# Linear attention: three of the four value and gate blocks projected wholly by fp32r parts, and the value copies moved behind the next exponentials

**Trace summary.** How to read it: one execution, slowest core, us unless ns; L and a number is a source line. 1 busy time by engine, 2 the same in 40 slices (tenths; PEclk the granted TensorE clock), 3 DMA queues, 4 the chain that set the end, 5 groups by cost and what they waited for, 6 DMA issues and landing times.

```text
span 1675.2 us, 20235 instructions
## 1 busy us (share of the span) xinstructions
PE 1331.6 (79%) x8270; PEld 860.3 (51%) x8270; DVE 662.2 (40%) x1097; ACT 445.4 (27%) x724; POOL 41.6 (2%) x52
## 2 busy tenths in 40 slices
PE   9999664375476899993754745559999999999997
PEld 8786121121121486851211211116888889888886
DVE  5664000000010379630000000004877677887767
ACT  4452000000000255520000000003444455654443
POOL 2000000000000103000000000000000000000000
PEclk9999888688788999997987877979999999999999
DMA  9778999999999954799999999999655763075650
GB/s 361 217 291 335 432 429 430 431 430 429 430 431 428 397 204 169 310 371 428 432 429 430 431 430 429 430 427 398 220 175 199 252 201 126 1 251 176 200 200 25
DMA packets 130565, 536.81 MB, mean 320 GB/s; under 512 B 8148, under 2 KB 71892, under 8 KB 102716
## 3 DMA queue, kind: packets, MB, share of 16 engines
q1 hardware_dynamic: 126480, 530.08, 79.2%
q10 hardware_dynamic: 2380, 2.31, 0.9%
q0 software_dynamic: 1632, 3.38, 0.6%
HBM read 533.12 MB, written 2.62 MB: 320 GB/s over the span
## 4 chain that ended last, share of the span: by engine, by line
PE 57%; DMA 37%; DVE 3%; ACT 1%; issue 1%; SPq 0%; DVEq 0%; ACTq 0%
PE bank L943 12%; DMA arena<-in_moe_w_down 10%; PE bank L2266 9%; DMA xT_pair<-in_moe_w_up 9%; PE bank L2304 7%; PE bank L1488 5%; DMA moe_slots<-in_moe_w_down 5%; PE bank L1532 5%; PE bank L2270 5%; DMA ring<-in_moe_w_up 5%; DMA ring<-in_moe_w_down 5%; DMA moe_slots<-in_moe_w_up 4%; PE bank L1815 2%; PE bank L580 2%; PE bank L1828 1%; PE bank L1471 1%
## 5 line engine op out<-in xcount | busy, mean ns | idle before, releaser
L1488 PE MATMUL bank<-ring,arena 128*32 128x512 f32 x960 | 210.7, 700 | 73.4 <-DMA arena<-in_moe_w_up 37.3
L859 DVE TENSOR_TENSOR w_lo<-ring,w_hi 128x1024 fp32r<-128x1024 f32 x149 | 180.6, 1221 | 81.4 <-ACT w_hi L854 80.9
L1532 PE MATMUL bank<-ring,arena 128*32 128x512 f32 x496 | 143.5, 697 | 56.0 <-DMA moe_slots<-in_moe_w_down 23.9
L854 ACT ACTIVATE w_hi<-ring 128x1024 fp32r<-128x1024 f32 x149 | 156.5, 1057 | 83.7 <-PE bank L943 37.8
L2266 PE MATMUL bank<-xT_parts,w_hi 128*128 128x512 f32 x496 | 177.1, 399 | 0.0
L1651 DVE TENSOR_TENSOR arena<-arena,bank 64x512 f32<-64x512 f32 x32 | 22.1, 691 | 383.1 <-ACT arena L1591 383.1
L1488 PE MATMUL bank<-moe_slots,arena 128*32 128x512 f32 x352 | 109.9, 780 | 57.3 <-DMA ring<-in_moe_w_up 31.1
L2270 PE MATMUL bank<-xT_parts,w_lo 128*128 128x256 f32 x496 | 139.0, 280 | 0.0
L1591 ACT ACTIVATE arena<-bank 64x512 f32<-64x512 f32 x32 | 18.8, 588 | 393.2 <-PE bank L1488 393.2
L1488 PEld LDWEIGHTS bank<-ring,arena 128*32 128x32 f32 x960 | 47.9, 125 | 146.5 <-issue 137.2
L1488 PE MATMUL bank<-arena 128*32 128x512 f32 x488 | 101.5, 690 | 25.7 <-DMA ring<-in_moe_w_up 15.3
(11 more groups left out here) (362 smaller groups left out, 2521.4 us busy)
## 6 DMA issues: line engine op xcount, KB each, us to landing
ring<-in_moe_w_up SPq DMA_DIRECT2D x24, 2048.0 KB, 38.8
ring<-in_moe_w_down SPq DMA_DIRECT2D x22, 2048.0 KB, 40.0
ring<-in_moe_w_gate SPq DMA_DIRECT2D x20, 2048.0 KB, 40.0
moe_slots<-in_moe_w_gate SPq DMA_DIRECT2D x18, 2048.0 KB, 36.9
arena<-in_moe_w_up SPq DMA_DIRECT2D x14, 2048.0 KB, 38.3
arena<-in_moe_w_gate SPq DMA_DIRECT2D x12, 2048.0 KB, 38.8
ring<-in_w_gate SPq DMA_DIRECT2D x22, 1024.0 KB, 5.2
ring<-in_w_up SPq DMA_DIRECT2D x22, 1024.0 KB, 5.2
```

What stands on the lines that cost most here:

```text
L854: nc.scalar.activation(dst, raw, ACT.Copy).then_inc(hi_ready, 1)
L859: nc.vector.tensor_tensor(lo, raw, hi.bitcast(F32), ALU.subtract).then_inc(split_ready, 1)
L1488: last = nc.tensor.matmul(ps[B_GU[j % 2]][32 * c:32 * c + 32, :], xin[:, j, k, :], w, start=(k == 0), stop=(k == KD - 1), tile_position=(0 ...
L1532: last = nc.tensor.matmul(ps[B_DN[c]][32 * j:32 * j + 32, :], hT[:, j // 2, at:at + CAP], slot_row(ud[j], f % 2)[:, c * HALF:(c + 1) * HAL ...
```

**Starting point.**

| | us |
|---|---|
| median of 3 runs (lowest to highest) | 1676.7 (1676.17 to 1676.99) |
| the profiled execution's own time | 1677.27 |
| its span in the profile | 1675.2 |
| TensorE busy over the span | 1331.6 (79%) |
| VectorE busy | 662.2 (40%) |
| ScalarE busy | 445.4 (27%) |
| 611 to 670 us (levels): TensorE / VectorE / ScalarE busy, of 59.0 | 58.81 / 47.77 / 30.11 |
| DMA share there | 0.36 |

**Computes.**

```python
def gla_mixer(x, w_in, gate_w, gate_b, norm_g, w_out):
    ...
    z = x @ w_in
    q, k, v, r, glr = jnp.split(z, [qk, 2 * qk, 2 * qk + D_MODEL, 2 * qk + 2 * D_MODEL], axis=-1)
    ...
    o_fwd = gla_chunked(q, k, v, loga[:, :, 0])
    o_bwd = flip_seq(gla_chunked(flip_seq(q), flip_seq(k), flip_seq(v), flip_seq(loga[:, :, 1])))
    o = head_norm(o_fwd + o_bwd, norm_g).astype(x.dtype)
    return (jax.nn.silu(r) * o) @ w_out
```

**Patch.** Blocks 0, 1 and 3 are projected by parts in all rows (`both_tiles`: chunk by chunk, both token tiles); block 2 stays half plain. That makes 30 chunks to split instead of 24; the output projection's chunks become 22 to 29. The raw weight of a block projected by parts is released at its second chunk's first matmul. The three split buffers go round in order to the end. On ScalarE the copies of block m to SBUF move behind the exponentials of the next level, and the splits are distributed over the levels anew.

```diff
-        gla_mix = Mixer(gla_u[0:4] + gla_u[5:12:2] + gla_u[12:16], 2, chunk0["gla"],
-                        {17: 0, 18: 2, 19: 1, 20: 0, 21: 2, 22: 1, 23: 0})
+        gla_mix = Mixer(gla_u[0:8] + gla_u[9:16], 2, chunk0["gla"],
+                        {c: (GLA_CHUNKS - 1 - c) % 3 for c in range(11, GLA_CHUNKS)})
+        HALF_FIRST = (8, 12, 16, 18)
+        WHOLE_SPLIT = (0, 1, 3)
...
+            def both_tiles(m, n):
+
+                c = HALF_FIRST[m] + n
+                pe.wait_ge(split_ready, gla_mix.at + c + 1)
+                for i in range(NT):
+                    for k in (2 * n, 2 * n + 1):
+                        for p, (wp, xp) in enumerate(PARTS):
+                            last = nc.tensor.matmul(ps[V_BANKS[2 * m + i]][:, :], (xT_hi3, xT_lo3)[xp][:, k, i * P:(i + 1) * P],
+                                                    split_buffer(wp, gla_mix.buffer(c))[:, k % 2 * HALF:(k % 2 + 1) * HALF],
+                                                    start=(k == p == 0), stop=(k == KD - 1 and p == 2))
+                            if n % 2 and i == p == 0 and k == 2 * n:
+                                last.then_inc(unit_done, 1)
+                last.then_inc(chunk_done, 1)
+
             def project(n, parts=range(2)):
                 m, i = n // 2, n % 2
...
-                if m == 3:
-                    pe.wait_ge(gv_ready, i + 1)
+                if n == 6:
+                    pe.wait_ge(gv_ready, 2)
+                if m in WHOLE_SPLIT:
+                    for part in parts:
+                        both_tiles(m, 2 * i + part)
+                    return
...
+            def value_rows(m):
+
+                if m in WHOLE_SPLIT:
+                    act.wait_ge(chunk_done, gla_mix.done(HALF_FIRST[m] + 3))
+                else:
+                    act.wait_ge(unit_done, gla_u[5 + 2 * m].done_at())
+                for i in range(NT):
...
@@ gla_scalar, after the exponentials of level n
-                elif n <= 5:
-                    hi(act, 10 + n)
-                if n > BLOCK_LEVEL:
-                    block_merge(n - 1)
-                if n == len(LEVELS) - 1:
-                    hi(act, 16, 17)
-                    block_merge(n)
-                if n % 2:
-                    m = n // 2
...
+                elif n == 1:
+                    hi(act, 11, 12, 13)
+                elif n == 2:
+                    value_rows(0)
+                    hi(act, 14)
+                elif n == 3:
+                    hi(act, 15, 16)
+                elif n == 4:
+                    value_rows(1)
+                    hi(act, 17)
+                elif n == 5:
+                    hi(act, 18, 19)
+                elif n == 6:
+                    block_merge(5)
+                    hi(act, 20, 21)
+                else:
+                    block_merge(6)
+                    value_rows(2)
+                    block_merge(7)
+                    value_rows(3)
+                    hi(act, 22, 23)
...
@@ gla_vector
-            lo(dve, 9, 10)
+            lo(dve, 9, 10, 11)
             dve.wait_ge(diag_psum, 1)
...
-                if n < 5:
-                    lo(dve, 11 + n)
-            lo(dve, 16, 17)
+                if n < 6:
+                    lo(dve, *((12, 13), (14,), (15, 16), (17,), (18, 19), (20, 21))[n])
+            lo(dve, 22, 23)
```

More of the change, by code:

```diff
@@ L828, in zT_vector @@
                                         ALU.subtract).then_inc(xlo_ready, 1)
-        MIX_CHUNKS, GLA_CHUNKS, FFN_CHUNKS = 32, 24, 3 * NF
+        MIX_CHUNKS, GLA_CHUNKS, FFN_CHUNKS = 32, 30, 3 * NF
         chunk0, chunks = {}, 0
@@ L960, in token_chunk @@
                 self.products(pe, c, [(ps[banks[i]][:, :], slice(k2 * HALF, (k2 + 1) * HALF),
-                                       (slice(None), c % 4 * 2 + k2, slice(i * P, (i + 1) * P)),
-                                       not onto and c % 4 * 2 + k2 == 0, c % 4 * 2 + k2 == KD - 1, False)
+                                       (slice(None), (c - self.count) % 4 * 2 + k2, slice(i * P, (i + 1) * P)),
+                                       not onto and (c - self.count) % 4 * 2 + k2 == 0, (c - self.count) % 4 * 2 + k2 == KD - 1,
+                                       False)
                                       for i in tiles for k2 in range(2)], operand, more=tiles == (0,))
@@ L1688, in wait_slot @@
                 elif u.slot == 10:
-                    sp.wait_ge(chunk_done, (ml_mix.done(29), gla_mix.done(21))[m])
+                    sp.wait_ge(chunk_done, (ml_mix.done(29), gla_mix.done(27))[m])
                 elif u.slot in SPLIT_SLOTS:
@@ L1822, in split_rows @@
                 m, i = n // 2, n % 2
-                for c in (8 + 2 * m, 9 + 2 * m):
+                for c in (HALF_FIRST[m], HALF_FIRST[m] + 1):
                     pe.wait_ge(split_ready, gla_mix.at + c + 1)
@@ L1949, in block_merge @@
                     ins.then_inc(lv_done, 1)
+            def value_rows(m):
[4 more added lines that the diff above has]
+                for i in range(NT):
+                    src = ps[V_BANKS[2 * m + i]][:, :]
+                    if m < 2:
+                        nc.scalar.activation(gl_v[:, i, m * HALF:(m + 1) * HALF], src, ACT.Copy).then_inc(gv_ready, 1)
+                    else:
+                        nc.scalar.activation(gl_r[:, i, (m - 2) * HALF:(m - 1) * HALF], src, ACT.Silu).then_inc(gr_ready, 1)
             key_rows(0)
@@ L1981, in gla_scalar @@
             head_scale(act, 1, 1)
-            hi(act, 18)
+            hi(act, 24)
             zT_scalar(act, 1, 1, xT3, lambda k: mix_cols[:, 8 + k:9 + k])
-            hi(act, *range(19, 24))
+            hi(act, *range(25, 30))
         def gla_vector(dve, link):
@@ L2071, in gla_vector @@
             zT_vector(dve, 1, 0, xT3)
-            lo(dve, 18)
+            lo(dve, 24)
             zT_vector(dve, 1, 1, xT3)
-            lo(dve, *range(19, 24))
+            lo(dve, *range(25, 30))
         def gla_gpsimd(pool):
```

**Estimate beforehand.** TensorE, never resting, was taken to bound linear attention: 2.8 us saved less a 3.8 us wait, then 1.4 and 0.5 regained, about 0.9 lost to late splits. Net nothing to 1 us: 1676.0 us, range 1672.8 to 1678.3.

**Effect.** Change in run time: +0.28%.

| | before | after |
|---|---|---|
| median of 8 runs (lowest to highest), us | 1676.53 (1676.04 to 1677.13) | 1681.33 (1680.1 to 1683.01) |
| profiled execution: own time / span, us | 1677.27 / 1675.2 | 1681.0 / 1679.0 |
| TensorE / VectorE / ScalarE busy, us | 1331.6 / 662.2 / 445.4 | 1339.0 / 670.5 / 448.9 |

The changed kernel takes 1.0028 of the time of before, 95% interval 1.0019 to 1.0037: slower, by 3.2 to 6.2 us.

A forecast was written before the change was run, and what follows sets the result against it.

The forecast's parts named there:

- what is saved: Linear attention on TensorE: six half projections turned wholly to parts, 2.73 us instead of 3.44 each, save 4.2 us in all.
- the wait for chunk 15: Second value block: VectorE finishes chunk 15 at 639.7 us, TensorE wants it at 635.9, so TensorE waits 3.8 us.
- The sum: VectorE from about 617.5 us: 1.3 diagonal, 5.2 query products, 10.9 merges with arguments, 4.8 low parts, ending at 639.7.
- level 3 comes 1.0 us late: TensorE's level 3 products: the 3.8 us wait exceeds the 2.8 us saved until there, so they start 1.0 us late.
- from there to the weighted values: After level 3: the last block gives 1.4 us, vanished small waits 0.5; weighted values start some 0.9 us earlier than before.
- the end of the levels: Splits of chunks 22 and 23 behind the last gate's Silu: low parts end near 679.3, delaying head statistics about 0.9 us.
- that it lasts: After linear attention: gains should last, as expert weights stream at 430 GB/s with DMA full and start after this stage.
- the copies: Value copies on ScalarE: moving them closes VectorE's 3.64 us gap, but puts two low parts into the first and third steps.
- the slower case: Query products at their longest throughout and TensorE's wait back in later steps: some 4 us more, 1681 us; slower 0.10.

**Why the prediction was wrong.**

It forecast 1676.0 us, no change to speak of (range 1672.8 to 1678.3); measured were 1681.3.

**Right: what is saved.** Six half projections by parts instead of plain were to give 0.71 us each, 4.2 in all, at 2.73 us for twelve matmuls by parts against 3.44 plain. In the changed kernel such twelve last 2.75 us at full clock.

**Right in kind, short in size: the wait for chunk 15.** Chunk 15, the last of the second value block, was to be late at TensorE by 3.8 us, because VectorE could not make its low part sooner; it was late by 5.04. The sum charged VectorE 5.2 us for three query products, room for GpSimd's interference beside one of them at less than its full length. They took 1.22, 1.22 and 3.36, together 5.8, and the first subtraction behind the second of them waited for GpSimd too (1.65 us for 0.68). The profile before already had the longer product, in a step where VectorE came to it without a gap:

```profile
635.86 3.35 DVE L2027 TENSOR_TENSOR arena<-arena 128x1024 f32<-128x1024 f32 x1
```

The 2.54 us that the prediction read stood behind the gap of 3.64 us that the change closes. So GpSimd's interference is not an extra of one instruction: when VectorE has no gaps, some instruction of nearly every level stands behind the key product, for up to 2.2 us. With that product cut to a quarter the kernel took 1677.9 us, level with before.

**The step that failed: "level 3 comes 1.0 us late".** It came 5.0 us late:

```profile
641.43 1.78 PE bank L1865 x16
```

is its start before, and after it is 646.44. About 1.2 of the 4.0 us missing are the longer wait, and 2.3 are a thing the prediction did not have at all: behind the idle 5.04 us the granted clock was mostly at 1.2 GHz (0.56 on average), and chunk 15's twelve matmuls took 5.08 us instead of 2.75. The rest are some tenths of waits and of shift before. With 20 small matmuls in the wait the clock stayed at 2.4 GHz, the twelve took 3.02, and the kernel came from 1.0028 of before to 1.0016 (the intervals overlap; the twelve matmuls carry the reading). An idle wait of TensorE was priced by its length only.

**Right: from there to the weighted values.** The last block and a small wait that goes were to give back 1.9 us; the weighted values start 3.3 us later than before, so 1.7 of the 5.0 came back.

**Right: the end of the levels.** The low parts of chunks 22 and 23 stand behind the last gate's Silu and were to delay the head statistics by 0.9 us. Weighted values and statistics before:

```profile
675.62 7.07 PE L1884 MATMUL bank<-arena 128*128 128x256 f32 x32
679.28 1.43 DVE L2062 BATCH_NORM_STATS2 stats<-bank 128x6 f32<-128x256 f32 x4 [6.34 <-PE bank L1884]
```

and after:

```profile
678.92 7.07 PE L1905 MATMUL bank<-arena 128*128 128x256 f32 x32
683.46 1.42 DVE L2101 BATCH_NORM_STATS2 stats<-bank 128x6 f32<-128x256 f32 x4
```

The first start 3.3 us later than before, the second 4.2, so 0.9 more. This was read from the trace, not tried by itself.

**Right, with the sign turned: that it lasts.** What is gained in this stage was to last; what is lost there lasts as well. The first expert starts 4.03 us late and the profiled spans differ by 3.8.

**Not priced: the copies.** Of these the prediction said that moving them closes VectorE's gap. It does, and with the copies moved alone the kernel took 1676.33 us, 0.9995 of before: no difference.

**Luck: the figure of the slower case.** The prediction named 1681 us, with a chance of 0.10 for any slower outcome, for the case that the query products ran at their longest throughout and TensorE's wait came back in the later steps. The figure is met, but not by that way: VectorE did stand behind GpSimd in every step from the third on (3.1 to 3.4 us for 1.21), yet no wait came back after 646.5 us of the span, and 2.3 us of the loss were the lower clock, which that case does not name.

The main cause, then: the change moves work from TensorE, 4.2 us, to VectorE, six low parts of 1.2 us, 7.3 us, and VectorE, which is held up in nearly every level by GpSimd's key product, had no such time left. With the second value block left half plain and one low part a step it still needed 8.05 us for a step that TensorE does in 7.95, and the kernel took 1677.6 us, level with before. With two low parts in a step it made TensorE wait 5.04 us in one place; the low clock behind the wait cost 2.3, the late splits 0.9. 5.0 + 2.3 + 0.9 - 4.2 = 4.0 us, which is what the first expert starts late; smaller terms of either sign (short waits, and the gap of 0.52 us before that is gone) are left out and nearly cancel. Of the median difference of 4.8 us the rest lies within the spread of the changed kernel's runs (1680.1 to 1683.0).

**What to carry to other kernels.**

Before work is moved off a full engine, add up the engine that takes it step by step, and compare with the step. Count every instruction that may have to stand behind another engine's at the length it has there, read from a place without a gap before it (3.35 us here, not 2.54); a gap that an order leaves open says less than that sum. Price a new idle wait of TensorE twice: its length, and the matmuls behind it at the lower clock (here 5.04 us and 2.3). Where such a wait can't be avoided, matmuls of no use that end just before the data come kept the clock here (20 of them, 4.62 us), but 42 ran past the data and made the kernel slower still, at 1683.6 us: count their instructions first.

**What was not expected of the hardware.**

TensorE's clock fell behind waits of 5.04, 3.75 and 2.93 us and stayed full behind 1.64 and 0.63 us; twelve matmuls of 512 columns took 5.08, 5.49 and 4.61 us behind the first three, against 2.75 to 3.02 at the full clock. The Trainium skill, "TensorE: Matmul & The Clock Gate", section "Part 1: The HAM clock gate (the "warmup" mystery)", says that the array's clock is throttled by default and that activity releases it; the trace agrees, with the granted clock at 0.56 after the wait of 5.04 us.

Which of VectorE and GpSimd is served first was not the same in every run. The low part of chunk 13 took 1.22 us in the profiled execution of the changed kernel and 3.4 us in three of the other runs, where GpSimd came first. Two of these three added only small matmuls on TensorE, and left VectorE's and GpSimd's instructions as they were; in both, chunk 15's low part ended 24.7 us after VectorE began with the diagonal, against 23.4 in the changed kernel.
